# Group queries and keys left in token order: strided reads move from the rotary add to the attention-score matmuls

## What was changed

Before, the rotary add of groups 1 and 2 reads its inputs with a stride of four tokens and writes queries and keys sorted by residue, so that the score matmuls read 128 neighbours. After, the add reads and writes in token order, as group 0's does, and the matmuls of groups 1 and 2 take every fourth token, both for the query (loaded) and for the key (moving). Shapes, counts, order and waits of all instructions are as before.

```diff
@@ a_scores
                 for g in (1, 2):
                     for h in range(2):
                         hs = slice(64 * h, 64 * h + 64)
-                        rs = slice(r * P, (r + 1) * P)
-                        last = pe.matmul(PS[:, 4 + h, P * (g + 1):P * (g + 2)], qk[hs, 2 * g, rs], qk[hs, 2 * g + 1, rs],
+                        last = pe.matmul(PS[:, 4 + h, P * (g + 1):P * (g + 2)], qk[hs, 2 * g, r:SEQ:4], qk[hs, 2 * g + 1, r:SEQ:4],
                                          start=True, stop=True)
@@ rope, a_rope
-            def rope(x, k, swaps, out, split=None):
+            def rope(x, k, swaps, out):
...
-                cut = lambda v: v if split is None else v.rearrange("p k (q r) -> p k r q", r=split)
-                dve.tensor_tensor(out, cut(x), cut(xs), ALU.add).then_inc(s_rope, 1)
+                dve.tensor_tensor(out, x, xs, ALU.add).then_inc(s_rope, 1)
...
-                    out = QK[e % 2][:, 2 * g:2 * g + 2]
-                    if g:
-                        rope(Z[:, slot:slot + 2, 0:SEQ], 2, 64 * (3 * e + g + 1), out.rearrange("p k (r q) -> p k r q", r=4), 4)
-                    else:
-                        rope(Z[:, slot:slot + 2, 0:SEQ], 2, 64 * (3 * e + g + 1), out)
+                    rope(Z[:, slot:slot + 2, 0:SEQ], 2, 64 * (3 * e + g + 1), QK[e % 2][:, 2 * g:2 * g + 2])
```

## The program it belongs to

```python
A_GROUPS = ((128, 1), (512, 4), (2048, 16))
def mixer_a(x, w_in, w_out, cos, sin):
    h = x @ w_in
    for gi, (window, dil) in enumerate(A_GROUPS):
        q, k, v = ...                      # group gi's columns of h
        q = apply_rope(q.reshape(B_, S, A_HEADS, HEAD_DIM), cos, sin)
        k = apply_rope(k.reshape(B_, S, A_HEADS, HEAD_DIM), cos, sin)
        # token t belongs to residue t % dil, and attends only inside it
        o, lse = banded_attention(strided(q), strided(k), strided(v), window // dil)
        ...
    wts = softmax(lses)
    return (sum of wts * o * silu(z)) @ w_out
```

## Baseline

| | us |
|---|---|
| median of 3 runs | 2712.75 |
| lowest, highest | 2711.99, 2713.75 |
| the profiled execution, its own time | 2711.99 |
| its span in the profile | 2709.9 |
| PE (TensorE matmul) busy | 2588.8 (96%) |
| PEld (TensorE weight load) busy | 2122.7 (78%) |
| POOL (GpSimd) busy | 1587.1 (59%) |
| DVE (VectorE) busy | 1393.6 (51%) |
| ACT (ScalarE) busy | 757.3 (28%) |

### Its profile

How to read it: one execution, slowest core, us unless ns; L and a number is a source line. 1 busy time by engine, 2 the same in 40 slices (tenths; PEclk the granted TensorE clock), 3 DMA queues, 4 the chain that set the end, 5 groups by cost and what they waited for, 6 DMA issues and landing times.

```text
span 2709.9 us, 40189 instructions
## 1 busy us (share of the span) xinstructions
PE 2588.8 (96%) x14696; PEld 2122.7 (78%) x14696; DVE 1393.6 (51%) x2051; ACT 757.3 (28%) x1566; POOL 1587.1 (59%) x1668
## 2 busy tenths in 40 slices
PE   5999988999999999999899999999999999899998
PEld 4878977888888886888677878778888887677776
DVE  3862544762662856805543333545444545546744
ACT  3223452211111123134421111322222223233523
POOL 1532324675675764544577777686666676656564
PEclk8998999999999999999999999999999999999999
DMA  5341131332232322111123232433333332223221
GB/s 227 120 163 32 40 145 58 117 124 93 93 124 94 124 86 66 55 55 55 63 85 93 93 93 87 115 112 93 100 102 100 96 96 84 86 69 101 79 94 62
DMA packets 79263, 255.57 MB, mean 94 GB/s; under 512 B 9872, under 2 KB 13712, under 8 KB 78864
## 3 DMA queue, kind: packets, MB, share of 16 engines
q1 hardware_dynamic: 61280, 210.59, 24.3%
q10 hardware_dynamic: 17840, 43.03, 5.1%
HBM read 236.28 MB, written 2.10 MB: 88 GB/s over the span
## 4 chain that ended last, share of the span: by engine, by line
PE 42%; POOL 30%; issue 19%; DVE 4%; ACT 2%; DMA 1%; POOLq 1%; SPq 1%; ACTq 0%; DVEq 0%
POOL w_lo L415 17%; POOL w_hi L413 10%; PE PS L421 8%; PE PS L424 8%; PE PS L422 8%; PE PS L1490 4%; PE PS L1492 4%; PE PS L1491 4%; POOL word L408 2%; PE PS L1477 1%; PE PS L1679 1%; DVE Z L2190 1%; DMA modt<-in_wmod 1%; DVE XL L2197 1%; PE PS L1647 1%
## 5 line engine op out<-in xcount | busy, mean ns | idle before, releaser
L415 POOL TENSOR_TENSOR w_lo<-raw,w_hi 128x512 fp32r<-128x512 f32 (+1 forms) x662 | 958.5, 1448 | 55.2
L421 PE MATMUL PS<-XH,w_hi 128*128 128x512 f32 x2168 | 821.9, 379 | 35.0 <-DVE XL L2534 8.1
L422 PE MATMUL PS<-XL,w_hi 128*128 128x512 f32 x2168 | 793.8, 374 | 0.0
L424 PE MATMUL PS<-XH,w_lo 128*128 128x512 f32 x2168 | 743.9, 374 | 0.0
L408 POOL TENSOR_TENSOR word<-ones 128x1 f32<-128x1 f32 x331 | 101.3, 306 | 1053.4 <-PE PS L424 675.5
L413 POOL TENSOR_SCALAR w_hi<-raw 128x512 fp32r<-128x512 f32 (+1 forms) x662 | 537.2, 811 | 0.0
L421 PEld LDWEIGHTS PS<-XH,w_hi 128*128 128x128 f32 x2168 | 411.1, 190 | 143.3 <-issue 18.5
L422 PEld LDWEIGHTS PS<-XL,w_hi 128*128 128x128 f32 x2168 | 411.4, 190 | 74.1
L424 PEld LDWEIGHTS PS<-XH,w_lo 128*128 128x128 f32 x2168 | 380.9, 189 | 59.2
L1490 PE MATMUL PS<-XH,w_hi 128*128 128x512 f32 (+1 forms) x640 | 236.3, 369 | 8.7 <-DVE XL L2197 8.7
L1492 PE MATMUL PS<-XH,w_lo 128*128 128x512 f32 (+1 forms) x640 | 229.4, 358 | 0.0
(11 more groups left out here) (322 smaller groups left out, 3245.6 us busy)
## 6 DMA issues: line engine op xcount, KB each, us to landing
raw<-in_wgu SPq DMA_DIRECT2D x88, 512.0 KB, 3.5
raw<-in_wa SPq DMA_DIRECT2D x80, 512.0 KB, 3.5
modt<-in_wmod SPq DMA_DIRECT2D x48, 512.0 KB, 9.6
raw<-in_win SPq DMA_DIRECT2D x48, 512.0 KB, 3.5
modv<-in_wmod ACTq DMA_DIRECT2D x48, 512.0 KB, 4.8
raw<-in_wdn SPq DMA_DIRECT2D x32, 512.0 KB, 3.5
QS<-Z ACTq DMA_DIRECT2D x100, 128.0 KB, 2.8
raw<-in_wout SPq DMA_DIRECT2D x16, 512.0 KB, 3.5
```

Source lines behind the costliest of these rows:

```text
L415: pool.tensor_tensor(lo, src, hi.bitcast(FP32), ALU.subtract).then_inc(s_split, 1)
L421: pe.matmul(acc(s)[:, a:b], hi, rh[:, i, a:b], start=i == 0, stop=False)
L422: pe.matmul(acc(s)[:, a:b], hi, rl[:, i, a:b], start=False, stop=False)
L424: last = pe.matmul(acc(s)[:, a:b], lo, rh[:, i, a:b], start=False, stop=i == k - 1)
```

## Forecast, written ahead of the run

TensorE was taken to bound the attention stretch: cheaper adds 0 us, strided loads 8 us after overlap, moving key 0 to 8 us, partly hidden behind each other, sum 9 us: 2712.75 + 9 = about 2722 us, range 2712 to 2735 us.

## On the chip

Run time went up by 0.62%.

| | before | after |
|---|---|---|
| median, us | 2713.25 (6 runs, 2709.12 to 2717.83) | 2733.08 (6 runs, 2730.84 to 2734.74) |
| ratio | | 1.0062, 95% interval 1.0051 to 1.0073 |
| profiled execution, its own time, us | 2711.99 | 2726.72 |

A forecast was written before the change was run, and what follows sets the result against it.

The forecast's parts named there:

- TensorE bounds the stretch: In the attention stretch TensorE's matmuls are busy 518.83 of 520.00 us, so savings on VectorE are off the path: 0 us.
- Sixteen rotary adds on VectorE: Rotary adds of groups 1 and 2 fall from 2.29 to 1.52 us; 12 us leave VectorE, 0 us for the kernel.
- A strided load costs 0.063 us more: Query loads in score blocks, priced from strided transposes: eight add 0.50 us a block, 16 us over 32 blocks if unhidden.
- The two heads' loads overlap: In the score blocks, two heads' loads use separate halves of the array; overlap leaves half of 16 us, 8 us.
- The moving key adds 0 to 8 us: Strided moving key in the score matmuls, with no measured price: estimated from the load's slowing, 0 to 8 us.
- The load term: Strided query loads in the 32 score blocks: 16 us if nothing hides them, 8 us where the two heads' loads overlap.
- The other side: Strided reads hide wholly in float32 passes, lighter VectorE disturbs GpSimd and transfers less: 2707 us; chance of faster 0.06.

## Looking back

### Why the direction was right and the size too small

The main cause: after the change, the attention-score matmuls of two of the three groups read every fourth float32, 16 bytes apart, where they read neighbours before. TensorE was already the full engine there. In each of the 32 score blocks (eight head pairs, four residues) the part that belongs to these groups went from 0.643 to 1.233 us, 18.9 us in all; the stage as a whole grew by 18.7 us, and the kernel by 0.62%, 14 to 20 us.

- *TensorE bounds the stretch, so that nothing VectorE saves counts.* Right. With the cheaper adds alone, and the matmuls reading neighbours, the kernel took 0.9997 of the time before (0.9987 to 1.0007), and the stage 507.0 us for 506.9.
- *Sixteen rotary adds on VectorE each become about 0.8 us cheaper, 12 us in all, and give the kernel 0 us.* Right: the adds of the stage took 56.4 us before and 43.1 us after, 13 us less, and the run with the cheaper adds alone shows no gain.
- *A strided load costs 0.063 us more, taken from strided transposes elsewhere in the kernel; eight in a block make 0.50 us and 16 us in all.* The size came out, by luck: with only the query strided, groups 1 and 2 of a block grew by 0.489 us, 0.061 us a load and 15.6 us in all. But it was not what a strided load cost those transposes. The prediction compared the length of two rows of four loads, 0.42 us in token order and 0.67 us strided, and these begin differently: in the first row the second load starts 0.06 us behind the first, in the second 0.23 us, and that is 0.17 of the 0.25 us. Four transposes in token order and four strided ones that both follow a product matmul, in the kernel before:

```profile
1783.68 0.59 PEld L612 LDWEIGHTS PS<-ident,Z 128*128 128x128 f32 x4
1783.91 0.60 PE L612 MATMUL PS<-ident,Z 128*128 128x128 f32 x4
1784.27 0.48 PE L421 MATMUL PS<-XH,w_hi 128*128 128x512 f32 x1
...
1789.72 0.67 PEld L612 LDWEIGHTS PS<-ident,Z 128*128 128x128 f32 x4
1789.95 0.63 PE L612 MATMUL PS<-ident,Z 128*128 128x128 f32 x4
1790.34 0.48 PE L421 MATMUL PS<-XH,w_hi 128*128 128x512 f32 x1
```

From the first transpose to the next product matmul it is 0.36 and 0.39 us: four strided loads cost TensorE 0.03 us there, under 0.01 us each.

- *The two heads' loads overlap, so half of it stays, 8 us.* This is the step that failed. With the query strided the pairs of score matmuls, one of each head, follow each other after 0.23 us instead of 0.11 us. That is 0.12 us more for two loads, so nothing of the 0.06 us per load was halved. The strided transposes, one load each over the whole array, follow each other after 0.11 to 0.12 us, about half of 0.23. This fits strided loads of the two heads that take turns at about 0.12 us each, but no run strides the query of one head alone, so how the two share is not shown.
- *The moving key adds 0 to 8 us, partly hidden behind the load.* The price was too low, the hiding was right. The key alone costs 14.3 us (block 1.089 us, whole kernel 1.0055 of before), yet it adds only 18.9 - 15.6 = 3.3 us once the query is strided too, inside the 0 to 8. With either operand strided alone, the pairs follow each other after 0.23 us, as they do with both: load and move overlap, and the slower of them sets the pace. What the second one adds lies almost all at the first pair, where the two do add up: the second pair starts 0.21 us behind the first before, 0.34 us with the query strided, 0.29 us with the key, 0.42 us with both.
- *Sum 9 us, 2722 us, range 2712 to 2735 us; measured 2733 us.* The load term was 8 us and measured 15.6 us; about 1 us was left for the key, and it adds 3.3 us. That makes 18.9 us for the 9 forecast. The upper end of the range held the time; the load unhalved and the key at its dearest would have summed to 24 us.
- *The other side, a lighter VectorE that helps GpSimd and the transfers.* GpSimd's busy time did fall, by 13 us over the kernel after and by 9 us (1587.1 to 1578.0) with the cheap adds alone, and the latter kernel took 0.9997 of the time before (0.9987 to 1.0007).

Why a stride of four costs and a stride of two hardly does: with stride 2 in both operands the block was 0.676 us and the kernel at 1.0004 of before; with stride 3 it was 0.954 us; with only the key spread, as two neighbours out of every eight tokens, as far apart on average as with stride 4, it was 0.663 us, for 1.089 us with only the key at plain stride 4. This fits a read in 16-byte pieces, in which a second element in the same piece costs no more and a lone one costs a second slot: all lone at stride 4 gives 0.59 us, half lone at stride 3 gives 0.31 us (half of 0.59 is 0.30), none lone at stride 2 and in pairs gives 0.03 and 0.02 us. The Trainium skill, Advanced Engine Details and Errata, SBUF Cachelines, states this rule (at least two hits in a 16-byte line for full speed); the runs at strides 2, 3 and 4 and with pairs agree. The Trainium skill, SBUF — State Buffer, Door 1, adds that float32 may be strided by four for free; if that means a step of four elements, the measured doubling of the pace, 0.11 to 0.23 us, is against it, and the measurement decides. Other element types and other alignments were not run, so the 16 bytes are shown for float32 alone.

### What to carry to other kernels

When data must be read with a stride somewhere, do it on the engine that has slack. Here the strided add cost VectorE 0.8 us each and the kernel no time that could be measured, and the same gather on the full TensorE cost 0.59 us a block and all of it counted. For float32 count the elements per 16 bytes, not the stride: two neighbours at a time, or a stride of two, were nearly free. Price the loaded and the moving operand each, and in a row of matmuls take the larger and not the sum; only at the first of the row did both count. Take such a price from the distance between starts, behind the same neighbour: the length of a merged row also holds how early its first record began.

### What the runs showed of the hardware that was not expected

A slow load lengthens the matmul records behind it, and not only its own: with the query strided and the key untouched, the matmul records went from 272 to 393 ns. So a longer matmul record does not tell which operand is slow. The load record does: 326 ns at the median with the query strided, 196 ns with only the key strided, 187 ns before.

Group 0's query is read at stride 4 in all these kernels, with 32 columns to a load and sixteen records in 0.62 us; its cost was not measured by itself.
